# Two chunked recurrences on one core: the second direction's attention products in two parts around the fourth level

### What does this kernel compute?

```python
def step(S, inp):                      # RWKV-7, one token
    r_t, w_t, kk_t, a_t, v_t, k_t = inp
    sa = jnp.einsum('dbhij,dbhj->dbhi', S, -kk_t)
    S = S * w_t[..., None, :] + sa[..., None] * (kk_t * a_t)[..., None, :] + v_t[..., None] * k_t[..., None, :]
    return S, jnp.einsum('dbhij,dbhj->dbhi', S, r_t)
...
def step(S, inp):                      # GLA, one chunk of 64 tokens
    qc, kc, vc, lac = inp
    b = jnp.cumsum(lac, axis=2)
    dec = jnp.exp(jnp.where(mask, b[:, :, :, None] - b[:, :, None, :], -jnp.inf))
    att = jnp.einsum('dbthk,dbshk,dbtshk->dbhts', qc, kc, dec)
    o = jnp.einsum('dbhts,dbshv->dbthv', att, vc) + jnp.einsum('dbthk,dbhkv->dbthv', qc * jnp.exp(b), S)
    ...
```

### What was edited?

On PE, `attention(1, c)` is cut in two: its levels 0 to 3 (those of bank 6) now stand between `joined(c, 4)` and `grown(c, 4)`, and levels 4 to 6 (bank 7) stay behind `grown(c, 4)`. The first part takes the waits for kT, KF and QF with it, the second keeps the one for `lm_done[1]`. On DVE, `pairs(0, c+1)` moves from before the sums of level 4 to behind them. No arithmetic is added or removed, and ACT, POOL and SP keep their order.

```diff
-                def attention(g, c):
+                def attention(g, c, levels):
                     u = c % NB
-                    for e in (bk_done if g == 0 else kT_done):
-                        pe.wait_ge(e, c + 1)
-                    if g:
+                    if levels.start == 0:
+                        for e in (bk_done if g == 0 else kT_done):
+                            pe.wait_ge(e, c + 1)
+                        pe.wait_ge(kf_done[g], c + 1)
+                        pe.wait_ge(qf_done[g], c + 1)
+                    if g and levels.stop == NA:
                         pe.wait_ge(lm_done[1], min(c + 2, NCH))
-                    pe.wait_ge(kf_done[g], c + 1)
-                    pe.wait_ge(qf_done[g], c + 1)
-                    for l in range(NA):
+                    for l in levels:
...
-                    attention(0, c)
+                    attention(0, c, range(NA))
                     joined(c, 4)
+                    attention(1, c, range(CA))
                     grown(c, 4)
-                    attention(1, c)
+                    attention(1, c, range(CA, NA))
                     joined(c, 5)
...
                         strict(1, c + 1)
+                    joined(c, 4)
+                    if more:
                         pairs(0, c + 1)
-                    joined(c, 4)
                     turned(c, 4)
```

### Where does the old version spend its time?

How to read it: one execution, slowest core, us unless ns; L and a number is a source line. 1 busy time by engine, 2 the same in 40 slices (tenths; PEclk the granted TensorE clock), 3 DMA queues, 4 the chain that set the end, 5 groups by cost and what they waited for, 6 DMA issues and landing times. The chain is left out here.

```text
span 3538.3 us, 90939 instructions
## 1 busy us (share of the span) xinstructions
PE 3141.9 (89%) x37105; PEld 2867.2 (81%) x37105; DVE 2277.5 (64%) x4492; ACT 1608.9 (45%) x2913; POOL 842.4 (24%) x1189
## 2 busy tenths in 40 slices
PE   7899989999599999999958961999999999999991
PEld 4887867677489889999947750999999999999991
DVE  4575549995477777788767758555555555555553
ACT  2313756665444444445455530444444444444442
POOL 0110000000166666666522201012111111211000
PEclk8999999999799999999979975999999999999996
DMA  5455336665544454444276632566655555665546
GB/s 181 130 176 166 92 90 206 199 205 154 177 105 106 122 143 106 98 102 102 65 192 185 179 109 87 174 192 202 191 191 191 183 187 179 199 206 185 187 144 220
DMA packets 582461, 557.99 MB, mean 158 GB/s; under 512 B 211406, under 2 KB 527118, under 8 KB 581178
## 3 DMA queue, kind: packets, MB, share of 16 engines
q1 hardware_dynamic: 551980, 465.10, 43.4%
q0 software_dynamic: 30160, 88.35, 9.0%
HBM read 416.10 MB, written 137.22 MB: 156 GB/s over the span
## 5 line engine op out<-in xcount | busy, mean ns | idle before, releaser
L3297 DVE TENSOR_TENSOR exp_wlo<-exp_raw,exp_whi 128x2048 fp32r<-128x2048 f32 x192 | 440.0, 2293 | 358.1 <-ACT exp_whi L3252 350.5
L3252 ACT CAST exp_whi<-exp_raw 128x2048 fp32r<-128x2048 f32 x189 | 360.0, 1905 | 73.3 <-DMA exp_raw<-in_w_up 73.3
L1030 PE MATMUL mix_acc<-proj_hThi,mix_wlo 128*128 128x448 f32 (+3 forms) x920 | 357.7, 389 | 14.7 <-DVE mix_wlo L1398 14.7
L1030 PE MATMUL mix_acc<-proj_hTlo,mix_whi 128*128 128x448 f32 (+3 forms) x920 | 336.4, 366 | 0.0
L1030 PE MATMUL mix_acc<-proj_hThi,mix_whi 128*128 128x448 f32 (+3 forms) x920 | 336.2, 365 | 0.0
L3181 PE MATMUL moe_o<-moe_hidhi,exp_wlo 128*128 128x272 f32 x1024 | 306.5, 299 | 0.0
L3168 POOL DMA_INDIRECT y<-moe_yo,exp_sel x32 | 51.3, 1603 | 1050.0 <-DVE moe_yo L3311 980.8
L3181 PE MATMUL moe_g<-moe_xThi,exp_wlo 128*128 128x272 f32 x1024 | 299.3, 292 | 1.0 <-DVE moe_xTlo L3301 1.0
L3181 PE MATMUL moe_u<-moe_xThi,exp_wlo 128*128 128x272 f32 x1024 | 297.1, 290 | 0.0
L3181 PE MATMUL moe_o<-moe_hidhi,exp_whi 128*128 128x272 f32 x1024 | 297.0, 290 | 0.0
L3181 PE MATMUL moe_u<-moe_xThi,exp_whi 128*128 128x272 f32 x1024 | 296.8, 290 | 0.0
(11 more groups left out here) (373 smaller groups left out, 8493.1 us busy)
## 6 DMA issues: line engine op xcount, KB each, us to landing
exp_raw<-in_w_gate SPq DMA_DIRECT2D x64, 1024.0 KB, 5.2
exp_raw<-in_w_up SPq DMA_DIRECT2D x64, 1024.0 KB, 5.2
exp_raw<-in_w_down SPq DMA_DIRECT2D x64, 1024.0 KB, 5.2
scn_plain<-rec SPq DMA_DIRECT2D x68, 384.0 KB, 3.6
rec<-mix_arena SPq DMA_DIRECT2D x24, 896.0 KB, 4.3
proj<-mix_out POOLq DMA_DIRECT2D x88, 224.0 KB, 2.5
scn_grc<-grec SPq DMA_DIRECT2D x136, 128.0 KB, 3.7
mix_arena<-in_w_ada SPq DMA_DIRECT2D x12, 1024.0 KB, 5.7
```

What stands on the lines that cost most here:

```text
L1030: mm = pe.matmul(acc[n % ACCS][0:width, 0:tn], wt[:, k, 0:width], hT[hp][:, k, t0:t0 + tn], start=k == 0 and i == 0, stop=k == KD - 1 and ...
L3252: act.copy(w[k % RING][0][:, :, :], raw[k % RAW][:, :, :]).then_inc(hi_done[k % RING], 1)
L3297: dve.tensor_tensor(w[k % RING][1][:, :, :], raw[k % RAW][:, :, :], w[k % RING][0][:, :, :], ALU.subtract).then_inc(lo_done[k % RING], 1)
```

### How long did it take before?

| | us |
|---|---|
| median of 3 runs | 3542.79 (3539.26 to 3542.97) |
| the profiled execution | 3540.1 |
| its span, first to last instruction | 3538.3 |
| the stage of the scans in it | 826.0 (951 to 1777) |

### Did it help?

The kernel needs nearly the same time, 0.27% more.

Before: 3542.23 us, median of 20 runs (3537.39 to 3548.06). After: 3551.98 us, median of 20 runs (3541.18 to 3559.03). The ratio is 1.0027, 95% interval 1.002 to 1.0035: 9.7 us slower, beside the forecast of +8.6. The profiled execution after took 3551.83 us. An "undisturbed chunk" is the shortest distance between two KR marks of the stage, read off the trace.

What follows compares the result with a forecast made beforehand. The prediction took the start of grown(c, 4) to set each chunk, with DVE pausing nowhere behind it. Swap +4.6, stops +5, relief -1 gave +8.6 us on 3540.1 profiled; with 2.7 for the median, 3551 us, range 3542 to 3559.

Steps and rivals of the forecast that it cites:

- The tie behind grown(c, 4): From grown(c, 4) to the next chunk's KR, DVE runs without a pause and keeps a constant 11.1 us.
- The undisturbed chunk: In a chunk without stops, grown(c, 4) starts at 1601.98 instead of 1602.20, a gain of 0.22 us.
- The swallowed stops: Ahead of grown(c, 4), PE's wait for Ys shrank after earlier stops; without it the late chunk loses 0.60 us.
- the swap: Ahead of grown(c, 4), attention(1, c)'s first part replaces each wait w for Ys, 0.85 - w per chunk; +4.6 us in sum.
- Stops in the newly packed stretch: PE's 56 loads from attention(1, c)'s first part through grown(c, 4) join the unbroken run and get stops: +5 us.
- Relief in the tail: At line 2136, a new PE pause just ahead absorbs some of about 4.8 us of stops: -1 us.
- places: Stops bound to places in the program, at PE's unbroken run's end; rival: they vanish when PE is less pressed, 3535, 6%.

Runs made afterwards that it cites:

- e5a: Changed kernel without the masking of direction 0's levels 0 to 3 after the first chunk; 3552.83 us, ratio 0.9994 to the kernel before.
- e5b: Kernel before without the masking of direction 0's levels 0 to 3 after the first chunk; 3554.31 us, ratio 0.9999 to the kernel before.
- e4: Both kernels without the chunk loads behind the first three chunks: before 3535.00 us (0.9945), changed 3531.64 us (0.9939).
- e6: e1 with direction 1's chunk loads issued behind the stores; 3530.24 us, ratio 0.9952 to the kernel before.
- e7: Changed kernel with direction 1's chunk loads issued behind the stores; 3540.76 us, ratio 0.9989 to the kernel before.
- e2: Changed kernel with DVE's order of before, so only the cut of attention(1, c) remains; 3559.83 us, ratio 1.0023 to the kernel before.
- e1: Kernel before with DVE's move alone, the sums of level 4 ahead of pairs; 3544.82 us, ratio 0.9981 to the kernel before.
- e4b: Kernel before without the chunk loads behind the first three chunks; 3535.00 us, ratio 0.9945 to the kernel before.
- e4a: Changed kernel without the chunk loads behind the first three chunks; 3531.64 us, ratio 0.9939 to the kernel before.

### Why was the prediction right?

Slower was given 0.48, and +8.6 us forecast; the runs measured +9.7, the stage of the profile +10.6. By its steps:

- **The tie behind grown(c, 4)**, 11.12 us, held, and DVE has no idle bracket from 1560.64 to KR. e5a confirms DVE as the limit after the change. For the kernel before it was half the story (e5b: PE's chain is as long). No term rested on that half.
- **The undisturbed chunk**, -0.22 us: measured -0.22, grown(c, 4) sooner by the same.
- **The swallowed stops**, +4.6 for the swap (the -0.22 is in it): ahead of grown(c, 4) the changed kernel takes 8.6 us more. Five of the new stops below, 3.8 us, lie there, and the other stops there have not grown, so about 5 is left for the swap. e4 shows it from the other side (0.3 us of cost before, 16.0 after), and e5b shows one stop being swallowed.
- **Stops in the newly packed stretch**, +5: the eight stops between joined(c, 4) and the end of grown(c, 4) are 1.05, 0.81, 0.58, 0.55, 0.64, 0.49, 0.77 and 0.33 us, 5.2 together.
- **Relief in the tail**, -1 (0 to -2): not borne out. Line 2136 fell by 13.6 - 11.2 = 2.4 us, and its stop of 3.1 is gone, but in the same chunk, the fourteenth, a stop of 2.21 now stands in the next joined(c, 1) (at 1312.62), where none was. From grown(c, 4) to the next KR the changed kernel takes 2.0 us more; 1.5 of them are the three new stops inside grown(c, 4), which leaves +0.6 in place of -1.

That the sum came so close is in part luck. The +5 was picked between 0 and 7.5 on the strength of one row, the relief came out with the wrong sign, and the runs of the changed kernel lie 18 us apart (3541 to 3559).

What the prediction had wrong was the word "places". It took the stops as bound to the length of PE's unbroken run; it did not see that the chunk loads decide whether most of them come at all (e4). It also left DVE's move without a price of its own: alone it brings the undisturbed chunk to 22.39 us, and the cut of attention(1, c) takes 0.37 of that back (e6, e7). That a shorter chunk brings more stops is not shown: e5a has the most, but e2 has more than e1 on the same chip, with a chunk as long as before. A version with the loads spread would have come out differently, and the profile of before held the hint: the stops' times could be laid beside the instruction queue's packets.

### What carries over to other kernels?

A wait that looks like idle time can be absorbing irregular stops of the same engine: before removing it, add up what the stops ahead of it would cost in the open (here 33 waits of 24.2 us against 28 us of work put in their place). Read the gain off the start of the instruction that the next stage hangs on, and check which of two chains of equal length that is by shortening one of them. Of two edits made together, time each alone: here one was a gain and the other the loss. Where pauses without a releaser grow as the engine gets denser, look at what the data queues carry in that time and spread the loads before reordering the engine.

### What did the runs show of the hardware?

**PE's stops lie multiples of 256 instructions apart and end behind a packet of instructions.** In the kernel after, from 1000 to 1750, 31 stops of 0.3 us or more stand outside line 2136 and the wait before gla_added. 30 of them end 1.2 to 1.7 us behind the end of a packet on the instruction queue; in the kernel before it is 15 of 16 (one of the 16: packet from 1574.15 to 1575.11, PE goes on at 1576.68). With 163 such packets in that time, a moment chosen at random would fall there 13 times in 100. Leaving out the one exception in each kernel, PE's instructions from one of these stops to the next (weight loads, matmuls and semaphore waits) number a multiple of 256 every time, to within one; 256 are about 125 weight loads, their matmuls and some six waits. And 16.4 KB per packet over 256 gives 64 bytes each. The Trainium skill (Perfetto Trace Analysis, section The 4-stage abstract model) gives 64 bytes for an instruction; the count agrees. These distances and counts are taken from the trace; no view prints them.

The Trainium skill (Runtime: NRT & Kernel Launch, section Instruction fetch mechanics) says that the next block is fetched while the current one runs and that its boundary is mostly hidden. Without the chunk loads the trace agrees (2.1 us of stops in 750, e4b); with them it does not (11.7 before, up to 28.0 in e5a). That the loads make the packets late is the plain reading, but it is argued. It stays open which of the loads matter, and whether it is the packet's start or its way that is late: nothing here took one kind of load away alone. The packets themselves are no shorter without the loads (median 1.0 us after, 1.2 in e4a).

**DVE and POOL in the same moment.** In e5b an add of DVE started 0.10 us behind a write of POOL; in the kernel before it started 0.09 ahead of it. Timeline of e5b: POOL's write, and PE's wait at values_seen of the next chunk.

```profile
1571.88 0.45 POOL L1926 TENSOR_TENSOR scn_kh<-scn_grc,scn_F 128x128 f32<-128x128 f32 x1 [8.14 <-PE scn_b L2040]
...
1575.71 0.78 PEld L2040 LDWEIGHTS scn_b<-scn_plain 64*64 64x64 f32 x24 [0.41 <-DVE scn_gS L2333]
```

Timeline of the kernel before: DVE's add and POOL's write.

```profile
1608.80 0.43 DVE L2322 TENSOR_TENSOR scn_AM<-scn_AM 128x256 f32<-128x256 f32 x1
...
1608.89 0.67 POOL L1926 TENSOR_TENSOR scn_kh<-scn_grc,scn_F 128x128 f32<-128x128 f32 x1 [7.94 <-PE scn_b L2040]
```

DVE's add takes 0.63 us in e5b (the row of 1571.98 above) against 0.43, POOL's write 0.45 against 0.67: whichever starts second is longer. This is so in every chunk where the two overlap. In e5b POOL starts first in 22 chunks, by 0.03 to 0.11 us, and the add ends 0.28 behind it each time; in the kernel before DVE starts first in 27, by 0.03 to 0.23, and POOL ends 0.31 to 0.32 behind the add each time. So the end of the second hangs on the end of the first, however early it began (read off the traces; no view prints it). In e5b that lies in DVE's tail, gS is late, PE waits 0.41 us for it, and the chunk is 23.16 us long instead of 22.98. It is one pair of instructions, not a study of the two engines.
